# ScalarE's row loads, state loads and the sample weights' round trip through HBM, moved to other steps of a two-layer decoder kernel

## The chip, the core and the metric

The kernel runs on one core of a Trainium2 chip. It has no peer cores and no collectives. The metric is the time of one execution in microseconds; lower is better. Five engines take part: TensorE (PE), VectorE (DVE), ScalarE (ACT), GpSimd (POOL) and SyncE (SP), which only starts transfers. Transfers started by SP, ACT and POOL run on the same 16 DMA engines, in three queues that the profile calls q1 (SP), q10 (ACT) and q0 (POOL).

## The reference, cut to what matters

One inference step runs over 256 prompt tokens and 8 samples of 8 tokens, with width 1024, all in float32. There are two layers. Each has a mixer and a mixture of experts:

```python
u = x * (1 + scale(c)) + shift(c)            # scale, shift, gate come from c @ ada_w
x = LayerNorm(alpha * x + (1 + gate(c)) * f(u))
```

In layer 0, `f` is gated linear attention (GLA): it reads a recurrent state per sample (`state_gla`, 4 heads of 128x256) and writes the new one. In layer 1 it is forgetting attention over paged keys and values. Between them the shared keys and values are computed from `x * (1 + scale_kv) + shift_kv`. The mixture routes each token to 8 of 64 experts, adds one shared expert, and weighs the results:

```python
idx, w = route(u)                            # 8 experts and 8 weights a token
y = sum_k w[k] * swiglu(u, exp[idx[k]]) + swiglu(u, shared)
```

## The kernel before, in words

Each engine has its own program, written out by hand; semaphores tie them together. No planner sets the order: it is the order of the lines in each engine's block.

**GLA stage.** It goes over three token tiles `t` = 0, 1 (128 prompt tokens each) and 2 (64 sample tokens). PE runs, per tile, decay products (L2287 to L2290), a 512-column gate product (L2182), transposes, the attention product (L2309), the output and state products (L2316, L2320), and between them eleven or so `ada` products (L2204) that make the modulation vectors; each of these needs a 2 MB weight load by SP (L663) into one of two slots, so a load starts only when the product two before its own has been read out. ACT copies from PSUM for each of these steps: L1121 (`w_in_out`), L1179 and L1188 (the transposed queries, which PE's L2309 waits for), L1208 and L1211 (root mean square of the output). ACT also starts the eight loads of sample states (`load_state(b)`, L1160, 512 KB each, in pieces of 1 KB): 0 to 4 in tile 0 ahead of L1121, and 5 to 7 in tile 1 behind the store of the prompt's state (L1202) and ahead of L1208. PE reads state `b` in tile 2.

**Experts stage**, once per layer. 64 experts `e` pass through three slots of the ring: SP loads 2 MB of gate and up weights (L689) when the gate product of expert `e - 3` is done, and 1 MB of down weights (L695) when its down product is done. PE runs per expert: gate and up (L2456), transposes of the next expert's rows (L2448), a transpose of the hidden values (L2463), down (L2468). ACT does, in `one(e, s, i)`, a copy of the last expert's result (L1276) and the SiLU (L1282); DVE multiplies (L1872), which PE's L2463 waits for. POOL gathers and scatters rows. ACT and DVE are in order, so what stands ahead of `one` on ACT delays that expert.

Groups `i` of three experts, from `SHARED_FROM` = 7 (expert 21) to `SHARED_TO` = 16 (expert 48), also carry the shared expert in nine parts (`shared_part`: L2429, L2435, L2442 on PE; L1257, L1261, L1265 on ACT). Around them ACT has more to start:

- ahead of group 7, in layer 0 only, `load_modulation(2, 1, "kv")`: scale and shift rows for the keys and values (L1049 and L1050, a 512 KB broadcast and 256 KB each), and `w_small` (L1300, 32 KB in pieces of 32 bytes);
- in group 7, the store of the sample tokens' weights `w8` to HBM (L1306, 2 KB), and in group 8 a wait for this store and then the reload in another layout, `w8_halves` (L1310), read by DVE at expert 43 (L1829);
- ahead of group 16, `load_gate`: the gate rows and two LayerNorm rows (L1049, L1050, L1064 twice; 1.8 MB).

DVE folds the LayerNorm rows into the scale and shift rows (`fold_norm`, L1542 to L1544) behind experts 50 and 51 of layer 0.

Of the kernel before, what the change touches and what calls it, by code (L numbers as in the profile page):

```python
# [14 lines left out]
D = 1024  # L15
KT = D // P
# [3 lines left out]
SHARED_FROM = 7  # L20
# [187 lines left out]
def hybrid_trunk_step(nc, W, O):  # L208
# [18 lines left out]
    with ctx:  # L227
# [806 lines left out]
        def _(act):  # L1034
# [128 lines left out]
            for t in range(3):  # L1163
# [7 lines left out]
                               ACT.Exp).then_inc(signal("e_end_ready"), 1)  # L1171
                if t == 0:
                    wait(act, "la_ready", 3)
                    for b in range(5):
                        load_state(b)
                w_in_out(GLA_FIRST, t)
                wait(act, "qdT_full", t + 1)
                bank3 = psum[3][:, :].rearrange("p (h n) -> p h n", h=GH)
# [7 lines left out]
                    src = bank3[:, :, 0:64].rearrange("p h (g j) -> p h g j", g=8)  # L1186
                run.settle()
                act.copy(diag, src).then_inc(signal("qdT_ready"), 1)  # L1188
                if t == ST:
                    for n in range(ST):  # L1190
                        gate_out(n)
                    for b in range(DB):
                        if b == 1:
                            w_in_out(GLA_FIRST + 1, t)
                            gate_out(t)
                        wait(act, "sup_ready", b + 1)
                        act.dma_start(O["gla_sample"][0, b].rearrange("h d e -> d h e"),
                                      state[b].rearrange("p (h e) -> p h e", h=GH))\
                           .then_inc(sem(f"state_stored{b}"), 16)
# [12 lines left out]
                   .then_inc(signal("rms_ready"), 1)  # L1212
                if t < ST:
                    w_in_out(GLA_FIRST + 1, t)
            turned_tile("gla_o", 0)
            turned_tile("gla_o", 1)
            u_ready(act, "gla_o", 2)
# [51 lines left out]
            def experts(l):  # L1269
# [24 lines left out]
                with act.Fori(1, SHARED_FROM) as i:  # L1294
                    for s in range(3):
                        one(i * 3 + s, s, i)
                if l == 0:
                    wait(act, "weighed", 1)
                    load_modulation(2, 1, "kv")
                    act.dma_start(w_small[:, :, 0:FH], W["kv_w_rest"][0].rearrange("p (c n) -> p c n", c=KT))\  # L1300
                       .then_inc(sem("router_loaded"), 16)
                for i in range(SHARED_FROM, SHARED_TO):
                    shared_part(l, *shared_step(i))
                    if i == SHARED_FROM:
                        wait(act, "weighed", l + 1)
                        act.dma_start(w8_d.rearrange("(p h) k -> p (h k)", h=2), w8[0:DB * DT, 2, :])\  # L1306
                           .then_inc(sem("w8_stored"), 16)
                    elif i == SHARED_FROM + 1:
                        act.wait_ge(sem("w8_stored"), 16 * (l + 1))
                        act.dma_start(w8_halves[:, :], w8_d).then_inc(sem("w8_halved"), 16)  # L1310
                    for s in range(3):
                        one(i * 3 + s, s, 0)
                load_gate(2 * l + 1)
                with act.Fori(SHARED_TO, 20) as i:
                    for s in range(3):
                        one(i * 3 + s, s, i)
                for e in range(60, 64):
# [176 lines left out]
        def _(dve):  # L1494
# [339 lines left out]
            def experts(l):  # L1834
# [57 lines left out]
                for e in range(15, 60):  # L1892
# [14 lines left out]
                    elif e == 49:  # L1907
                        wait(dve, "over_turned", l + 1)
                        index_rows(run, slice(NE, BLOCKS * NE), psum[6][:, 0:(BLOCKS - 1) * NE])
                        dve.nop().then_inc(signal("over_placed"), 1)  # L1910
                    elif e in (50, 51) and l == 0:
                        fold_norm(1, 2, e - 50)
                    elif e > 56:
                        if e == 57:
                            dve.wait_ge(sem("gate_loaded"), 16 * 4 * (2 * l + 2))
                            wait(dve, "sh_out", 3 * l + 3)
                        keep(e - 57)
# [898 lines left out]
```

## Time and profile before

| what | value |
|---|---|
| median of 3 runs | 1989.26 us (1988.98 to 1990.42) |
| the profiled execution, its own time | 1986.65 us |
| its span in the trace | 1985.1 us |
| PE busy | 1612.7 us (81%) |
| DVE, POOL, ACT busy | 628.3, 334.1, 278.6 us |
| DMA, mean over the span | 340 GB/s |
| HBM read, written | 651.03 MB, 46.94 MB |

The span is what the trace covers; the execution's own time is 1.55 us longer, and the median of the runs 2.61 us above that. Times below are microseconds from the start of the span. In rows of the timeline the number in brackets is how long the engine sat idle ahead of that group, and what ended it. "issue" there means that the engine waited for nothing that the profile shows. ACTq is ACT's sequencer: its rows are the transfers that ACT starts, with the time that the start itself took.

### The profile page before, as it was taken

How to read it: one execution, taken by the hardware profiler on the slowest of the kernel's cores; microseconds unless marked ns; L12 is line 12 of the kernel's file. 1: busy time of each engine (PE TensorE's matmuls, PEld its weight loads, DVE VectorE, ACT ScalarE, POOL GpSimd, SP SyncE). 2: the span in 40 equal slices, each digit the busy share in tenths (PEclk: the TensorE clock that was granted, in tenths of full speed). 3: DMA queues.
4: the chain of work that ended last, by engine and by line, in shares of the span. 5: the costliest groups of instructions: out<-in, count | busy, mean ns of one | idle time of the engine just before them, and what ended most of it. 6: DMA issues, size and time to landing. Idle time of an engine off the chain costs nothing. (4 is left out here: it accounts for less than half of the span.)

```text
span 1985.1 us, 32240 instructions
## 1 busy us (share of the span) xinstructions
PE 1612.7 (81%) x12465; PEld 987.1 (50%) x12466; DVE 628.3 (32%) x1718; ACT 278.6 (14%) x609; POOL 334.1 (17%) x411
## 2 busy tenths in 40 slices
PE   6997989587768998777799877786887899887775
PEld 4455655354434555443466655544544555544442
DVE  1112246511403332221421244447213233321225
ACT  0221221011001111010012122211010111110110
POOL 3000100122212222221000100000222222222220
PEclk8998999799989999998889898887999999999997
DMA  9479874699998999997844399995899999999965
GB/s 348 185 266 358 311 290 159 264 424 423 424 353 318 394 422 421 412 422 317 367 146 177 106 376 369 372 362 201 341 424 423 409 420 405 422 419 407 410 273 242
DMA packets 113861, 674.03 MB, mean 340 GB/s; under 512 B 26679, under 2 KB 39095, under 8 KB 73300
## 3 DMA queue, kind: packets, MB, share of 16 engines
q1 hardware_dynamic: 66736, 571.24, 71.5%
q10 hardware_dynamic: 21236, 54.92, 7.7%
q0 software_dynamic: 25776, 46.27, 6.4%
q8 instruction: 82, 1.34, 0.3%
q14 instruction: 31, 0.25, 0.0%
HBM read 651.03 MB, written 46.94 MB: 352 GB/s over the span
## 5 line engine op out<-in xcount | busy, mean ns | idle before, releaser
L2456 PE MATMUL bank<-ring,work 128*64 128x256 f32 x4128 | 483.4, 387 | 94.2 <-DMA ring<-in_exp_w 91.1
L2456 PEld LDWEIGHTS bank<-ring,work 128*64 128x64 f32 x4128 | 328.2, 139 | 285.6 <-issue 101.2
L2468 PE MATMUL bank<-ring,work 128*64 128x512 f32 x1032 | 254.6, 611 | 63.7 <-DVE work L1874 60.4
L887 POOL DMA_INDIRECT work<-u_d,work x128 | 130.9, 1023 | 784.0 <-DVE work L1842 460.4
L1842 DVE COPY work<-work 128x1 int32<-128x1 int32 (+1 forms) x128 | 19.3, 153 | 661.9 <-ACT work L1282 661.1
L2182 PE MATMUL bank<-ring,uT 128*128 128x512 f32 (+1 forms) x768 | 219.3, 500 | 3.2 <-DMA ring<-in_fox_w_o 2.3
L2182 PEld LDWEIGHTS bank<-ring,uT 128*128 128x128 f32 (+1 forms) x768 | 104.8, 168 | 112.0 <-issue 98.7
L894 POOL DMA_INDIRECT pair_d<-work x128 | 132.4, 1035 | 116.0 <-issue 68.6
L2468 PEld LDWEIGHTS bank<-ring,work 128*64 128x64 f32 x1032 | 74.5, 138 | 153.1 <-issue 148.8
L1276 ACT COPY work<-bank 128x512 f32<-128x512 f32 x128 | 75.0, 586 | 399.7 <-PE bank L2468 370.9
L2448 PE MATMUL bank<-ident,work 128*128 128x128 f32 x516 | 97.5, 312 | 11.9 <-DMA work<-u_d,work 11.9
L1282 ACT ACTIVATE work<-bank 128x128 f32<-128x128 f32 x128 | 35.5, 277 | 506.5 <-PE bank L2456 506.5
L2448 PEld LDWEIGHTS bank<-ident,work 128*128 128x128 f32 x516 | 72.5, 209 | 62.3 <-issue 62.3
L1839 DVE COPY work<-bank 128x512 f32<-128x512 f32 x128 | 87.1, 681 | 1.3 <-PE bank L2448 1.3
L2463 PE MATMUL bank<-ident,work 128*128 128x128 f32 x129 | 42.7, 331 | 41.4 <-DVE work L1872 32.4
L2600 PE MATMUL bank<-uT,ring 128*128 128x320 f32 x256 | 73.0, 448 | 0.0
L2204 PE MATMUL bank<-ring,cT 128*32 128x128 f32 x1792 | 63.8, 304 | 9.4 <-DMA ring<-in_ada_w 8.4
L2204 PEld LDWEIGHTS bank<-ring,cT 128*32 128x32 f32 x1792 | 55.4, 123 | 17.9 <-DMA ring<-in_ada_w 10.0
L2600 PEld LDWEIGHTS bank<-uT,ring 128*128 128x128 f32 x256 | 50.4, 198 | 22.2 <-issue 3.2
L1874 DVE COPY work<-bank 128x128 f32<-128x128 f32 x128 | 37.3, 291 | 54.3 <-PE bank L2463 54.3
L869 POOL DMA_DIRECT2D mod_d<-ada_out x24 | 17.2, 716 | 210.1 <-DVEq L1512 205.4
L2463 PEld LDWEIGHTS bank<-ident,work 128*128 128x128 f32 x129 | 18.0, 139 | 66.7 <-DVE work L1872 65.5
(372 smaller groups left out, 1515.1 us busy)
## 6 DMA issues: line engine op xcount, KB each, us to landing
ring<-in_exp_w SPq DMA_DIRECT2D x128, 2048.0 KB, 21.1
ring<-in_exp_w SPq DMA_DIRECT2D x128, 1024.0 KB, 20.4
ring<-in_ada_w SPq DMA_DIRECT2D x24, 2048.0 KB, 11.7
ring<-in_cache_k SPq DMA_DIRECT2D x64, 512.0 KB, 14.5
ring<-in_cache_v SPq DMA_DIRECT2D x64, 512.0 KB, 15.9
ring<-in_gla_w_in SPq DMA_DIRECT2D x6, 2048.0 KB, 17.3
ring<-pair_d ACTq DMA_DIRECT2D x6, 2048.0 KB, 21.9
ring<-in_kv_w_mod SPq DMA_DIRECT2D x4, 2048.0 KB, 10.6
```

The lines of the kernel that those rows point to most:

```text
L887: pool.indirect_dma_start(out=xg[:, s, :], out_offset=None, in_=u_d, in_offset=bass.IndirectOffsetOnAxis(ap=xi[:, s:s + 1], axis=0), bound ...
L894: pool.indirect_dma_start(out=pair_d, out_offset=bass.IndirectOffsetOnAxis(ap=yi[:, s:s + 1], axis=0), in_=y_sb[:, s, :], in_offset=None, ...
L1276: act.copy(y_sb[:, s, :], psum[3 + s][:, :]).then_inc(sem("y_ready"), 1)
L1839: dve.tensor_copy(xT[:, s, :], psum[3 + s][:, :]).then_inc(sem("xT_ready"), 1)
L1874: dve.tensor_copy(hT[:, s, :], psum[s][:, 2 * P:3 * P]).then_inc(sem("hT_ready"), 1)
L2182: ins = mm(out, uT[:, c, t0:t0 + r], ring_pair(unit)[:, c, cols], start=(c == 0), stop=(c == KT - 1), skip_group_check=(t == ST))
L2204: ins = mm(psum[ada_banks(n).bank(n)][32 * i:32 * i + 32, 0:P], cT[:, c, :], ring_pair(unit)[:, c, i * P:(i + 1) * P], start=(c == 0), sto ...
L2448: ins = pe.transpose(psum[3 + s][:, j * P:(j + 1) * P], xg[:, s, j:512:4], ident[:, :])
L2456: ins = mm(psum[s][64 * c:64 * c + 64, 0:2 * P].rearrange("p (a n) -> p a n", a=2), xT[:, s, j * P + 64 * half:j * P + 64 * half + 64], gu ...
L2463: pe.transpose(psum[s][:, 2 * P:3 * P], hs[:, s, :], ident[:, :]).then_inc(event, 1)
L2468: ins = mm(psum[3 + s][64 * c:64 * c + 64, :], hT[:, s, 64 * f:64 * f + 64], w[:, f, c * 512:(c + 1) * 512], start=(f == 0), stop=(f == 1) ...
L2600: ins = mm(psum[lin.bank(job)][:, 0:TOK], ring_pair(unit)[:, c, i * P:(i + 1) * P], uT[:, c, :], start=(c == 0), stop=(c == KT - 1))
```

## The change

All of it is on ACT, but for `fold_norm` on DVE. State loads 0 and 1 go to the end of tile 0, loads 2 to 4 to tile 1 behind L1188; 5 to 7 stay. In the experts, the `w8` store comes first; scale rows, shift rows and `w_small` follow it, one behind each expert of group 7 (layer 0). The wait for the store and the reload go from group 8 to group 11 (expert 33), in both layers. The rows of `load_gate` go out one part ahead of each of experts 48, 49 and 50, in both layers; group 16 is written out for this. `fold_norm` goes behind experts 53 and 54.

```diff
                 if t == 0:
                     wait(act, "la_ready", 3)
-                    for b in range(5):
-                        load_state(b)
                 w_in_out(GLA_FIRST, t)
...
                 act.copy(diag, src).then_inc(signal("qdT_ready"), 1)
+                if t == 1:
+                    for b in range(2, 5):
+                        load_state(b)
...
                 if t < ST:
                     w_in_out(GLA_FIRST + 1, t)
+                if t == 0:
+                    for b in range(2):
+                        load_state(b)
...
-                if l == 0:
-                    wait(act, "weighed", 1)
-                    load_modulation(2, 1, "kv")
-                    act.dma_start(w_small[:, :, 0:FH], W["kv_w_rest"][0].rearrange("p (c n) -> p c n", c=KT))\
-                       .then_inc(sem("router_loaded"), 16)
+                def load_next(s):
+                    if s == 0:
+                        load_mod(2, mscale, "scale_kv", 1, sem("mod_loaded"))
+                    elif s == 1:
+                        load_mod(2, mshift, "shift_kv", 1, sem("mod_loaded"))
+                    else:
+                        act.dma_start(w_small[:, :, 0:FH], W["kv_w_rest"][0].rearrange("p (c n) -> p c n", c=KT))\
+                           .then_inc(sem("router_loaded"), 16)
+
                 for i in range(SHARED_FROM, SHARED_TO):
                     shared_part(l, *shared_step(i))
                     if i == SHARED_FROM:
                         wait(act, "weighed", l + 1)
                         act.dma_start(w8_d.rearrange("(p h) k -> p (h k)", h=2), w8[0:DB * DT, 2, :])\
                            .then_inc(sem("w8_stored"), 16)
-                    elif i == SHARED_FROM + 1:
+                    elif i == SHARED_FROM + 4:
                         act.wait_ge(sem("w8_stored"), 16 * (l + 1))
                         act.dma_start(w8_halves[:, :], w8_d).then_inc(sem("w8_halved"), 16)
                     for s in range(3):
                         one(i * 3 + s, s, 0)
-                load_gate(2 * l + 1)
-                with act.Fori(SHARED_TO, 20) as i:
+                        if i == SHARED_FROM and l == 0:
+                            load_next(s)
+                for s in range(3):
+                    if s == 0:
+                        load_mod(2 * l + 1, mgate, "gate_m", l, sem("gate_loaded"))
+                    else:
+                        w = (W["ln_g"], W["ln_b"])[s - 1]
+                        act.dma_start(ln[:, s - 1, :], row(w[l, 1], D)).then_inc(sem("gate_loaded"), 16)
+                    one(SHARED_TO * 3 + s, s, 0)
+                with act.Fori(SHARED_TO + 1, 20) as i:
...
-                    elif e in (50, 51) and l == 0:
-                        fold_norm(1, 2, e - 50)
+                    elif e in (53, 54) and l == 0:
+                        fold_norm(1, 2, e - 53)
```

## Rows read from the trace of the kernel before

**Rows 1.** The page, the chain that ended last: shares of the span by engine.

```profile
DMA 21%; PE 17%; DVE 4%; SPq 2%; issue 1%; ACT 1%; ACTq 0%; DVEq 0%; POOLq 0%
```

**Rows 2.** PE's L2463, experts 20 to 63: layer 0, then layer 1.

```profile
L2463 PE MATMUL bank<-ident,work x44: 327/328/475, 539.9 to 929.5; 128*128 128x128 f32 x44
...
L2463 PE MATMUL bank<-ident,work x44: 327/328/332, 1561.8 to 1929.5; 128*128 128x128 f32 x44
```

**Rows 3.** PE's waits in these two stretches (total, times, longest): layer 0, then 1.

```profile
PE bank L2456 <- DMA ring<-in_exp_w: 27.2, 18, 5.5
PE bank L2463 <- DVE work L1872: 24.6, 8, 15.5
...
PE bank L2456 <- DMA ring<-in_exp_w: 31.7, 25, 5.2
...
PE bank L2463 <- DVE work L1872: 1.5, 6, 0.7
```

**Rows 4.** Stretches: us, busy PE, PEld, DVE, ACT, POOL, then clock, DMA share, GB/s.

```profile
440.00:540.00 100.00, 77.22 (x532) 42.83 (x532) 28.28 (x95) 9.94 (x24) 22.48 (x22) 1.00 1.01 424
539.93:929.47 389.54, 313.58 (x2094) 183.87 (x2094) 107.39 (x335) 42.02 (x99) 87.98 (x86) 0.96 0.95 388
1561.80:1929.50 367.70, 310.42 (x2094) 182.93 (x2094) 100.42 (x329) 42.21 (x99) 86.55 (x84) 1.00 0.97 400
```

**Rows 5.** ACT's timeline, layer 0, experts 20 to 24.

```profile
541.63 0.61 ACTq L1300 DMA_DIRECT2D w_small<-in_kv_w_rest  x1
...
549.82 10.53 ACTq L1306 DMA_DIRECT2D w_d<-w  x1
...
599.32 0.58 ACT L1276 COPY work<-bank 128x512 f32<-128x512 f32 x1 [18.18 <-DMA w_d<-w]
```

**Rows 6.** The same store in layer 1, ACT's timeline.

```profile
1571.70 0.49 ACTq L1306 DMA_DIRECT2D w_d<-w  x1
```

**Rows 7.** From issue to landing: the two `w8` stores (L1306), then `w_small` (L1300).

```profile
DMA to landing us min/median/max: 6.8/27.9/49.1
...
DMA to landing us min/median/max: 55.2/55.2/55.2
```

**Rows 8.** ACT's timeline in the GLA stage, tiles 0 and 1.

```profile
156.23 16.97 ACTq L1160 DMA_DIRECT2D ln<-in_state_gla  x2
173.25 0.58 ACT L1121 COPY work<-bank 128x512 f32<-128x512 f32 x1 [17.05 <-issue]
...
230.97 7.67 ACTq L1160 DMA_DIRECT2D work<-in_state_gla  x3
238.69 0.38 ACT L1208 ACTIVATE mshift<-bank 128x256 f32<-128x256 f32 x1 [26.13 <-issue]
```

**Rows 9.** PE's timeline in the GLA stage.

```profile
174.99 2.08 PE L2309 MATMUL bank<-mshift,mgate 128*128 128x128 f32 x8 [9.97 <-ACT work L1188]
177.00 3.64 PE L2204 MATMUL bank<-ring,cT 128*32 128x128 f32 x64
...
184.53 1.74 PE L2204 MATMUL bank<-ring,cT 128*32 128x128 f32 x56
...
213.52 1.16 PE L2309 MATMUL bank<-mshift,mgate 128*128 128x128 f32 x8
...
222.96 1.95 PE L2204 MATMUL bank<-ring,cT 128*32 128x128 f32 x64 [0.82 <-DMA ring<-in_ada_w]
...
242.91 2.38 PE L2182 MATMUL bank<-ring,uT 128*64 128x256 f32 x20 [0.45 <-ACT work L1121]
```

**Rows 10.** Issue to landing, `ada` loads: four from 180.7 to 201.2, three from 225.0 to 239.7.

```profile
DMA to landing us min/median/max: 8.0/8.5/8.7
...
DMA to landing us min/median/max: 9.9/10.5/10.7
```

**Rows 11.** Issue to landing, the three state loads of tile 1.

```profile
DMA to landing us min/median/max: 13.0/20.0/26.2
```

**Rows 12.** SP's timeline: `ada` load that the product at 184.53 reads.

```profile
165.08 0.33 SPq L663 DMA_DIRECT2D ring<-in_ada_w  x1
```

## The prediction

> **What bounds the kernel now.** I began with the page. The chain that ended last gives DMA 21% and PE 17% [rows 1], so no single engine sets the end, and the question is asked stage by stage: does ACT stand in front of PE or of the weight loads where the change touches it?
>
> The two experts stages came next, since they are the same program on the same amount of weights. From expert 20 to expert 63, PE's L2463 takes 389.6 us in layer 0 and 367.7 us in layer 1 [rows 2]. The 21.9 us between them splits with PE's waits and its busy time: L2463 waits 24.6 us for DVE's product in layer 0 and 1.5 in layer 1; against that, the waits for expert weights are 27.2 and 31.7 us [rows 3]; PE is busy 313.58 and 310.42 us [rows 4]. That is +23.1, -4.5 and +3.2, together 21.8. So layer 0 loses some 22 us that layer 1 does not, and of this 4.5 had been taken back by waiting less for weights.
>
> ACT's timeline names the place. The start of the `w8` store at 549.82 takes 10.53 us, and ACT's next copy but three waits 18.18 us for that store [rows 5]. In layer 1 the same start takes 0.49 us [rows 6]. From issue to landing the store takes 49.1 us in layer 0 and 6.8 in layer 1; `w_small`, issued 8 us ahead of it in layer 0 alone, takes 55.2 [rows 5, 7]. The store lands right behind the five transfers ahead of it. DVE's L1872 waits for ACT, L2463 for DVE, the ring's slots for PE: while ACT stands, everything does.
>
> In the GLA stage, PE sits idle 9.97 us ahead of L2309, for ACT's L1188 [rows 9]. ACT was busy starting the last two of five state loads: 16.97 us for the two, and L1121 waited 17.05 us on nothing but that [rows 8].
>
> **The change part by part: the experts of layer 0.** What is removed is the store behind the bulk loads. It now goes first, with nothing ahead, as in layer 1: I take layer 1's 0.49 us and 6.8 us [rows 6, 7]. The wait for it stands at expert 33, twelve experts of some 7 us behind the store, so it is free. What is moved: four row starts and `w_small` go behind experts 21 to 23. A start takes about 0.6 us [rows 5], and ACT is busy 42.02 of 389.54 us, idle 7.9 us an expert [rows 4]; two starts an expert hide there. If that cover were gone the five would cost 3 us. The bytes are not removed: scale and shift rows are 1.57 MB, at 424 GB/s [rows 4] 3.7 us of all DMA engines. Layer 1 has none of this, so it is added to its time. Layer 1 moves 400 GB/s on average, not 424 [rows 4], so there are gaps that could take it; some lie at the stage's end where they do not help. Between 0 and 3.7 us I take the middle, 1.9. The sum for this stage is 21.9 - 1.9 = 20.0 us, ends 18.2 and 21.9.
>
> A rule of the Trainium skill bears on this. Its page "DMA: Bandwidth & Descriptors", section "Issuing engines are not separate DMA queues", says that transfers of all issuing engines end up on the same 16 DMA engines and interleave, so that spreading them saves only the sequencer's time. By it the rows still cost their full share, and the sum for the stage would be 18.2 us instead of 20.0. The 400 GB/s leaves room for either.
>
> **Layer 1, the gate rows and the fold: 0.** The `w8` wait had no length in layer 1. The 1.8 MB of `load_gate` move with the same total in both layers, in a stretch where the weights run at 424 GB/s or near it; four starts of about 0.5 us lie in ACT's idle time, now in three places. `fold_norm` is three DVE operations, moved by three experts; DVE is busy 107.39 of 389.54 us, idle 6.4 us an expert [rows 4], and nothing is added. The reload of `w8` goes out at expert 33, and DVE reads it at expert 43, some 70 us later. If the bursts cost something of their own, spreading could gain a microsecond; I count none.
>
> **The GLA stage.** Removed: the 9.97 us idle. What follows it also ran slowly: L2309 took 2.08 us against 1.16 in tile 1, and the `ada` product 3.64 against 1.95 [rows 9], which is half the rate, right behind an idle PE. That is 0.9 + 1.7 = 2.6 more. Together 12.6.
>
> Against this, three terms. First, the `ada` load issued at 165.08 [rows 12] is read at 184.53 [rows 9]. Pulled 12.6 us forward, the product comes 6.9 us after the load's start, and such a load takes 8.0 to 8.7 us where no state loads run [rows 10]: 1.1 to 1.8 us of new wait, say 1.6. Second, loads 2 to 4 now start in tile 1, where PE already waited 0.82 us for an `ada` load [rows 9]. Where four 512 KB transfers of ACT ran beside them, `ada` loads took 9.9 to 10.7 us instead of 8.0 to 8.7 [rows 10]: 2 us more. I take 2.0, with 0 and twice that, 4.0, as ends, since two such loads can be hit. Their own starts are hidden: ACT has nothing to do until the prompt's state is ready, which was 18.5 of the 26.13 us of idle ahead of L1208 (26.13 - 7.67) [rows 8]. Third, the group at the end of that gap (L1202 and loads 5 to 7) now finds a fuller queue. Before, its last three starts took 7.67 us [rows 8], with three transfers out ahead of the last. A load lands 13.0 to 26.2 us after its issue [rows 11]; loads 2 to 4 have 18 us, so one of them may still be out, with 26.2 - 18 = 8.2 us to go. ACT's L1208 comes later by 0 to 8.2 us, and PE follows at once, for it already waited 0.45 us for ACT there [rows 9]. I take 2.5, as the last of three lands nearer 20 than 26. The sum is 12.6 - 1.6 - 2.0 - 2.5 = 6.5 us; the ends are 12.6 - 1.8 - 4.0 - 8.2 = -1.4 and 12.6 - 1.1 = 11.5.
>
> Everything together is 20.0 + 6.5 = 26.5 us. From the profiled execution's own 1986.65 that is 1960.2, and from the median of the runs, 2.6 higher, 1962.8 us.
>
> **The rivals.**
>
> *The state loads only move their block.* The experts' 20.0 us come, the GLA stage gives 0 or so: L1208 in tile 1 is late by what tile 0 gained. For it: each start beyond three out took 7 us and more, and PE stands right behind ACT at 242.91 with 0.45 us. Against: 18 us between the two groups. Time 1989.3 - 20.0 = 1969.3.
>
> *A start still blocks in group 7.* `w_small`'s or the shift rows' start waits for room, as the `w8` store's did. Price: the first of the two stalls returns, 7.6 us of the 23.1 (L2463's longest wait, 15.5, is the second). For it: the same six transfers. Against: they now start over some 16 us, and five in a row did not block. Time 1962.8 + 7.6 = 1970.4.
>
> *States come too late.* Loads 2 to 4 are issued nearly 50 us later. If one landed after its sample's turn, PE would wait in tile 2. Load 2's new place was at about 212.5 (231 less the 18.5 us of gap) and tile 2's gate product, ahead of all samples, at 242.91 [rows 8, 9]: over 30 us, and the slowest state load took 26.2 [rows 11]. It decides only beyond that. With `w_small`'s 55.2 us [rows 7] in its place PE would wait up to 25 us: 1987.8 at worst. The Trainium skill, "DMA: Bandwidth & Descriptors", "Rules for kernel authors", asks for the reverse of this edit: issue early, wait late. By it this edit alone would lose; the 26.2 us speaks against.
>
> *Slower.* `fold_norm` waits on DVE, ahead of expert 54's product, for LayerNorm rows issued at expert 50 instead of 48. It has three experts of slack, about 25 us. Later than that, each microsecond stops DVE, PE and the ring. To undo 26.5 us the row must land 52 us after issue; to be 0.2% slower, 56. Only `w_small`, in 32-byte pieces, took 55.2; 4 KB rows have no reason to. Time with 57 us: about 1994.
>
> *No change.* Both stalls are covered by something else, such as the weights' rate. Layer 1 shows that it isn't so. Time 1989.3.
>
> **How the numbers follow.** Forecast 0.72; the block moves 0.16; a start still blocks 0.05; late states 0.03; slower 0.02; no change 0.02. The ends of the sum give 18.2 - 1.4 = 16.8 and 21.9 + 11.5 = 33.4 us, so 1972.5 and 1955.9; with half a microsecond or so for the runs' own spread and a little for the bursts I give 1955 to 1974, which takes in the first two rivals. 0.2%, or 4 us, is about what a measurement of this kernel can tell from no change. The cases that end more than 4 us below the median sum to 0.95 with two thirds of the late states, and the rest of those goes to no change, 0.03.
>
> **What the new profile would show.** Right: the `w8` store in layer 0 starts in about 0.5 us and lands in under 15; no wait of ACT for it; experts 20 to 63 of layer 0 take 368 to 371.5 us; L2463's waits for DVE fall from 24.6 to about 1.5, and those for weights rise to about 33; PE's idle ahead of L2309 in tile 0 is gone, with the granted clock at its full level behind it. Wrong: ACT's L1208 in tile 1 idle for more than 10 us on starts; a start of more than 2 us in group 7; a wait for a state load in tile 2; DVE waiting for LayerNorm rows in layer 0's experts. The forecast fails if the GLA stage gives nothing, or if layer 0's weights run into a limit that layer 1 does not meet.

## The result, and the profile after

| | median (range), runs | ratio to before | profiled execution: own time, span |
|---|---|---|---|
| before | 1988.83 us (1983.45 to 1993.01), 9 | | 1986.65, 1985.1 us |
| changed | 1976.46 us (1973.42 to 1984.31), 9 | 0.9944, interval 0.9927 to 0.9962 | 1976.83, 1975.1 us |

The change makes the kernel faster by 12.4 us in the medians and 9.8 us in the profiled executions. The forecast was 26.5 us faster (1962.8 us, range 1955 to 1974): right in sign, but the gain is less than half of it, and the median lies outside the range.

Where the 10.0 us of span went can be read by cutting both traces at the first transpose of hidden values of an expert (L2463 before, L2479 after). Experts are counted from 0; all times are microseconds. Each stretch is one execution, the profiled one.

| stretch | before | changed | difference | predicted |
|---|---|---|---|---|
| start to layer 0's expert 0 | 380.5 | 375.1 | -5.5 | -6.5 |
| layer 0, experts 0 to 20 | 159.4 | 159.6 | +0.2 | 0 |
| layer 0, experts 20 to 24 | 60.6 | 41.7 | -18.9 | |
| layer 0, experts 24 to 48 | 195.4 | 204.1 | +8.7 | |
| layer 0, experts 48 to 63 | 133.6 | 136.3 | +2.8 | |
| layer 0, experts 20 to 63, sum | 389.5 | 382.1 | -7.4 | -20.0 |
| between the layers' experts | 472.0 | 472.3 | +0.3 | 0 |
| layer 1, experts 0 to 63 | 527.9 | 529.6 | +1.7 | 0 |
| rest | 55.6 | 56.4 | +0.8 | 0 |

The table names the miss at once. By expert 24 the kernel was 5.5 - 0.2 + 18.9 = 24.2 us ahead. Over the next 39 experts it gave back 11.5 of it.

**The stalls are gone, as forecast.** ACT's timeline of the changed kernel, layer 0, expert 21 on (columns: start, duration, what, and in brackets the idle time ahead):

```profile
544.52 0.50 ACTq L1314 DMA_DIRECT2D w_d<-w  x1
545.12 0.59 ACT L1280 COPY work<-bank 128x512 f32<-128x512 f32 x1 [0.22 <-issue]
548.13 0.28 ACT L1286 ACTIVATE work<-bank 128x128 f32<-128x128 f32 x1 [2.42 <-PE bank L2472]
548.19 0.37 ACTq L1049 DMA_DIRECT2D mscale<-mod_d  x1
548.59 0.65 ACTq L1050 DMA_DIRECT2D mscale<-mod_d  x1
...
555.13 0.36 ACTq L1049 DMA_DIRECT2D mshift<-mod_d  x1
555.52 0.63 ACTq L1050 DMA_DIRECT2D mshift<-mod_d  x1
...
562.02 0.61 ACTq L1307 DMA_DIRECT2D w_small<-in_kv_w_rest  x1
```

The store's start takes 0.50 us where it took 10.53, and the copy behind it waits 0.22 us; the 18.18 us wait for the store [rows 5] has no successor. The store lands in 6.9 us, not 49.1 [rows 7].

**What took their place.** PE's waits in experts 20 to 63 of the changed kernel (total, times, longest), layer 0 and then layer 1:

```profile
PE bank L2472 <- DMA ring<-in_exp_w: 42.4, 26, 5.4
...
PE bank L2479 <- DVE work L1888: 0.8, 5, 0.2
```

```profile
PE bank L2472 <- DMA ring<-in_exp_w: 31.7, 24, 4.4
...
PE bank L2479 <- DVE work L1888: 0.7, 4, 0.2
```

The wait for DVE fell from 24.6 to 0.8 us, but the wait for weights rose from 27.2 to 42.4 [rows 3], not to the 33 that I had named. Layer 1, which I had used as the template for layer 0, has 31.7. So 15.2 of 23.8 us turned into waits for weights.

The stretches of the changed kernel show the same from the DMA side (columns as in [rows 4]): layer 0 in three parts, all of it, and layer 1.

```profile
534.63:576.30 41.67, 36.01 (x215) 22.77 (x215) 5.61 (x21) 4.11 (x10) 8.16 (x8) 0.92 0.97 374
576.30:780.42 204.12, 177.37 (x1209) 106.68 (x1209) 67.24 (x226) 25.17 (x59) 49.13 (x48) 1.00 1.00 412
780.42:916.76 136.34, 100.72 (x671) 55.16 (x671) 34.56 (x88) 12.94 (x30) 30.68 (x30) 0.97 0.94 377
534.63:916.76 382.13, 314.10 (x2093) 184.61 (x2093) 107.42 (x335) 42.21 (x99) 87.97 (x86) 0.98 0.98 396
1549.41:1918.74 369.33, 312.11 (x2093) 184.47 (x2094) 100.44 (x329) 42.21 (x99) 86.55 (x84) 0.99 0.97 398
```

For layer 0 the DMA share rises from 0.95 [rows 4] to 0.98, and between experts 24 and 48 it is 1.00. Between those experts no more time can be had by keeping PE or ACT from stalling. Finer slices of the kernel before, around its two stalls, show what the stalls were worth:

```profile
556.00:562.00 6.00, 0.35 (x1) 0.18 (x1) 0.35 (x2) 0.77 (x2) 0.00 (x0) 0.52 1.00 358
562.00:570.00 8.00, 7.53 (x42) 3.73 (x42) 0.95 (x3) 0.62 (x2) 2.05 (x2) 0.72 0.73 261
...
590.00:600.00 10.00, 0.00 (x0) 0.00 (x0) 0.00 (x0) 0.68 (x2) 0.00 (x0) 0.50 0.45 192
600.00:610.00 10.00, 8.38 (x48) 4.47 (x50) 4.29 (x15) 0.95 (x3) 2.47 (x3) 0.80 0.54 166
```

While PE stood in the first stall, the DMA engines were full (1.00): they filled the ring's slots and carried the rows. They were idle only for 0.27 x 8 = 2.2 us behind it. In the second, longer stall they ran dry, with 0.55 x 10 + 0.46 x 10 = 10.1 us idle. That is 12.3 us of idle DMA time for 23.1 us of PE's wait, and even of that not all came back.

**The GLA stage.** PE's timeline of the changed kernel, the places of [rows 9] and the new waits:

```profile
162.81 1.95 PE L2220 MATMUL bank<-ring,cT 128*32 128x128 f32 x64 [0.53 <-DMA ring<-in_ada_w]
164.69 1.16 PE L2325 MATMUL bank<-mshift,mgate 128*128 128x128 f32 x8
...
167.52 1.96 PE L2220 MATMUL bank<-ring,cT 128*32 128x128 f32 x64 [1.67 <-DMA ring<-in_ada_w]
...
174.41 1.96 PE L2220 MATMUL bank<-ring,cT 128*32 128x128 f32 x64 [1.09 <-DMA ring<-in_ada_w]
...
203.57 1.16 PE L2325 MATMUL bank<-mshift,mgate 128*128 128x128 f32 x8
...
215.75 3.31 PE L2220 MATMUL bank<-ring,cT 128*32 128x128 f32 x64 [3.57 <-DMA ring<-in_ada_w]
```

The 9.97 us idle is gone, and the attention product runs in 1.16 us instead of 2.08. In tile 1 it starts 213.52 - 203.57 = 10.0 us sooner. Then PE waits 3.57 us for an `ada` load, and the product behind takes 3.31 instead of 1.95 us. The wait of 0.53 us ahead of the first attention product is no new one: the same product waited 0.70 us in the kernel before. ACT's timeline there:

```profile
189.37 1.37 ACTq L1160 DMA_DIRECT2D work<-in_state_gla  x2
...
202.03 0.38 ACTq L1160 DMA_DIRECT2D mgate<-in_state_gla  x1
202.44 1.08 ACTq L1160 DMA_DIRECT2D ln<-in_state_gla  x2
...
225.41 6.40 ACTq L1160 DMA_DIRECT2D work<-in_state_gla  x3
231.86 0.38 ACT L1209 ACTIVATE mshift<-bank 128x256 f32<-128x256 f32 x1 [29.25 <-issue]
```

The five moved starts block nobody; the last group takes 6.40 us for its three (before 7.67, [rows 8]). The `ada` load that PE waits for was started by SP at 203.70, beside loads 2 to 4, and landed in 12.0 us, where the earlier ones of [rows 10] took 8.0 to 8.7.

### The profile page after: what moved, and what is told of

It is laid out like the page before. It is cut to its first block and busy times, and to the rows that moved or that the text cites. A ratio compares the mean times of both kernels' runs of the same rounds, so it can differ in the third digit from the quotient of the medians.

```text
span 1975.1 us, 32229 instructions
## 1 busy us (share of the span) xinstructions
PE 1612.6 (82%) x12465; PEld 987.4 (50%) x12466; DVE 628.5 (32%) x1718; ACT 278.6 (14%) x609; POOL 334.1 (17%) x411
## 5 line engine op out<-in xcount | busy, mean ns | idle before, releaser
L887 POOL DMA_INDIRECT work<-u_d,work x128 | 130.9, 1022 | 778.1 <-DVE work L1858 423.2
L2464 PEld LDWEIGHTS bank<-ident,work 128*128 128x128 f32 x516 | 72.3, 209 | 62.1 <-issue 62.1
L2616 PEld LDWEIGHTS bank<-uT,ring 128*128 128x128 f32 x256 | 50.5, 199 | 22.1 <-issue 3.2
L2479 PE MATMUL bank<-ident,work 128*128 128x128 f32 x129 | 42.4, 329 | 18.4 <-DVE work L1888 9.2
L1525 DVE TENSOR_TENSOR ada_out<-bank,ada_bias 128x128 f32<-128x128 f32 x28 | 8.2, 292 | 138.3 <-PE bank L2220 134.4
```

The lines of the kernel that those rows point to most:

```text
L887: pool.indirect_dma_start(out=xg[:, s, :], out_offset=None, in_=u_d, in_offset=bass.IndirectOffsetOnAxis(ap=xi[:, s:s + 1], axis=0), bound ...
L2464: ins = pe.transpose(psum[3 + s][:, j * P:(j + 1) * P], xg[:, s, j:512:4], ident[:, :])
L2479: pe.transpose(psum[s][:, 2 * P:3 * P], hs[:, s, :], ident[:, :]).then_inc(event, 1)
L2616: ins = mm(psum[lin.bank(job)][:, 0:TOK], ring_pair(unit)[:, c, i * P:(i + 1) * P], uT[:, c, :], start=(c == 0), stop=(c == KT - 1))
```

## The experiments

Each kernel was timed beside the kernel before on the same chip; between the kernels the chips can differ. In the diffs "before" or "changed" says from which kernel it starts. The ratio is always to the kernel before. "e0" is the time of layer 0's expert 0 (the whole GLA stage lies ahead of it), "20-63" the length of layer 0's experts 20 to 63, "between" the stretch between the layers' experts.

| kernel | median us | ratio, interval | e0 | 20-63 | between |
|---|---|---|---|---|---|
| before | 1988.7 to 1990.3 | | 380.5 | 389.5 | 472.0 |
| changed | 1976.46 | 0.9944, 0.9927 to 0.9962 | 375.1 | 382.1 | 472.3 |
| states_only | 1984.61 | 0.9982, 0.9963 to 1.0001 | 373.8 | 390.5 | 468.2 |
| store_first | 1978.98 | 0.9937, 0.9920 to 0.9953 | 380.3 | 382.7 | 476.3 |
| gates_burst | 1974.04 | 0.9915, 0.9898 to 0.9931 | 375.9 | 381.6 | 472.5 |
| late_reload | 1978.17 | 0.9950, 0.9937 to 0.9963 | 381.8 | 383.7 | 474.0 |
| small_early | 1977.04 | 0.9941, 0.9920 to 0.9962 | 375.6 | 381.9 | 469.9 |
| rows_tail | 1971.77 | 0.9904, 0.9881 to 0.9927 | 374.6 | 381.5 | 470.3 |
| rows_end | 1972.08 | 0.9912, 0.9878 to 0.9946 | 378.1 | 374.2 | 477.0 |
| rows_62 | 1975.36 | 0.9932, 0.9915 to 0.9948 | 374.8 | 376.9 | 477.6 |
| states_sooner | 1972.60 | 0.9926, 0.9901 to 0.9951 | 372.9 | 381.6 | 474.3 |
| best_spread | 1973.37 | 0.9926, 0.9909 to 0.9942 | 370.9 | 376.7 | 475.6 |
| best_burst | 1971.36 | 0.9914, 0.9896 to 0.9932 | 372.2 | 376.8 | 475.8 |
| end_sooner | 1968.72 | 0.9903, 0.9887 to 0.9920 | 370.3 | 373.8 | 477.5 |

A look down the columns tells what a number is good for. Layer 0's 20-63 repeats within about 1 us among kernels that have the same transfers there. "e0" is less exact: the seven kernels with the changed kernel's state loads reach it at 373.8 to 378.1 us, the three with those of before at 380.3 to 381.8. "Between", which few of the edits touch, spreads from 468 to 476 by itself, and the medians with it. So the arguments below rest on the stretch that an edit touches, and the medians only say which sign the whole has.

### Taking the change apart

**states_only** (from before): the state loads' move alone.

```diff
                 if t == 0:
                     wait(act, "la_ready", 3)
-                    for b in range(5):
-                        load_state(b)
...
+                if t == 1:
+                    for b in range(2, 5):
+                        load_state(b)
...
+                if t == 0:
+                    for b in range(2):
+                        load_state(b)
```

> The kernel before with the state loads alone moved, nothing else. Both theories of the experts stage say that the 5.5 us by which the changed kernel reached its first expert are due to this part: first L2463-like transpose of layer 0 about 5.5 us sooner than before. From there the kernel is the one before: experts 20 to 63 of layer 0 again 389.5 us, and the whole 5.5 us (4.5 to 6.5) faster than before. If the gain of this part is lost again behind PE's run of the experts, the whole is less than 3 us faster.

Measured: e0 6.7 us sooner, 20-63 longer by 1.0 us. The GLA stage's part is real and stands by itself. The whole is not clear: the ratio of 0.9982 is 3.6 us, with an interval that holds both no change and 7 us.

**store_first** (from before): only the order in the experts; the rows stay in one burst, right behind the store.

```diff
-                if l == 0:
-                    wait(act, "weighed", 1)
-                    load_modulation(2, 1, "kv")
-                    act.dma_start(w_small[:, :, 0:FH], ...).then_inc(sem("router_loaded"), 16)
...
                            .then_inc(sem("w8_stored"), 16)
+                        if l == 0:
+                            load_modulation(2, 1, "kv")
+                            act.dma_start(w_small[:, :, 0:FH], ...).then_inc(sem("router_loaded"), 16)
```

> The kernel before with the w8 store alone put ahead of the row loads, which still go out in one burst in group 7; wait for the store still in group 8, gate rows still in one burst. Theory of bytes (layer 0's experts are limited by what the 16 DMA engines must move, busy 371 to 374 us in both kernels, so only their idle time can be gained): experts 20 to 63 of layer 0 take 380 to 383 us, as in the changed kernel, and the whole is 7 to 10 us faster than before. Theory of layer 1 (my prediction: without the stall layer 0 is layer 1 plus 2 us, and spreading or the small pieces cost the rest): 370 to 375 us, 15 to 19 faster.

Measured: 20-63 takes 382.7 us, against 382.1 of the whole change. Putting the store first gives all that the experts gain. Neither the distance of the reload nor the spreading of the rows adds anything that shows. The same six transfers go out here in one burst with the store first, and none of their starts takes more than 0.88 us; so the number of transfers on their way alone is not what blocked the store.

**gates_burst** (from changed): the gate rows in one go ahead of expert 48, as before.

```diff
-                for s in range(3):
-                    if s == 0:
-                        load_mod(2 * l + 1, mgate, "gate_m", l, sem("gate_loaded"))
-                    else:
-                        w = (W["ln_g"], W["ln_b"])[s - 1]
-                        act.dma_start(ln[:, s - 1, :], row(w[l, 1], D)).then_inc(sem("gate_loaded"), 16)
-                    one(SHARED_TO * 3 + s, s, 0)
-                with act.Fori(SHARED_TO + 1, 20) as i:
+                load_gate(2 * l + 1)
+                with act.Fori(SHARED_TO, 20) as i:
```

> The changed kernel with the gate rows in one burst ahead of expert 48 again. In the changed kernel experts 48 to 63 lost 1.9 us in layer 1 and up to 3 in layer 0 against before. If the spreading did that: experts 20 to 63 of layer 1 take 367.6 us instead of 369.3, those of layer 0 380 to 381 instead of 382.1, and the whole is 3 us faster than the changed kernel. If the loss is from run to run, both stay within 0.5 us.

Measured: 20-63 of layer 0 is 381.6 us (changed 382.1), experts 48 to 63 of layer 1 take 131.8 us (changed 133.1, before 131.3). That looked like a microsecond lost by spreading; the pair best_spread and best_burst below says the opposite (130.9 spread, 133.3 burst). Among the kernels that spread the rows the same stretch takes from 130.7 (states_sooner) to 133.1 us, so no difference shows.

### Where the experts' gain went

My theory from here on: in layer 0's experts the DMA engines are the bound. A stall of PE is worth only the time for which they ran dry, and each byte in that stretch costs its full time. The rival is the prediction's own: a stall is worth its length, and the rest is something particular to the rows' new place.

**late_reload** (from before): one line; the first stall stays, the second goes.

```diff
-                    elif i == SHARED_FROM + 1:
+                    elif i == SHARED_FROM + 4:
```

> The kernel before with one edit: the wait for the store and the reload go from group 8 to group 11 (expert 33), in both layers; rows, store, states stay where they were. The second stall of layer 0 (ACT waiting for the store, PE held 15.5 us) is gone, the first (the store's start, 10.5 us) stays. Theory of bytes (in layer 0 the weights are set by what the DMA engines can carry, and a stall is only worth the time in which they had nothing to do): the engines of the kernel before stood idle for about 18 of the 389.5 us of experts 20 to 63, about 10 of them in the second stall, so these experts take 382 to 386 us. Theory of the stall's length (my prediction's): they take 389.5 - 15.5 = 374 us.

Measured: 383.7 us. The store's start still blocks:

```profile
551.29 10.99 ACTq L1306 DMA_DIRECT2D w_d<-w  x1
562.38 0.58 ACT L1276 COPY work<-bank 128x512 f32<-128x512 f32 x1 [10.71 <-issue]
```

Taking away 15.5 us of stall gave 5.8 us, and PE's waits in 20-63 say why: weights from 27.2 up to 35.7 us.

```profile
PE bank L2456 <- DMA ring<-in_exp_w: 35.7, 23, 5.4
...
PE bank L2463 <- DVE work L1872: 9.2, 5, 8.1
```

The first stall, 8.1 us long here, is worth 383.7 - 382.7 = 1.0 us, by the difference to store_first. That is no more than this stretch differs between kernels with the same transfers. So the order of the store, which I had read as the cause of both stalls, matters little as long as the reload is late; and the rival of the stall's length (374 us) is refuted.

**small_early** (from changed): `w_small` loaded ahead of the experts.

```diff
+                if l == 0:
+                    act.dma_start(w_small[:, :, 0:FH], ...).then_inc(sem("router_loaded"), 16)
...
-                    else:
-                        act.dma_start(w_small[:, :, 0:FH], ...).then_inc(sem("router_loaded"), 16)
```

> The changed kernel with one edit: w_small (32 KB in pieces of 32 bytes) is loaded ahead of layer 0's experts instead of behind expert 23. Theory of bytes: 1024 small pieces cost the DMA engines little (some 9 ns each over 16 engines, 0.6 us), so experts 20 to 63 of layer 0 stay at 381.5 to 382.1 us and experts 24 to 48 near 204. Rival: the small pieces hold up the weights' transfers beside them, as the long landing of w_small (55 us) may mean; then experts 24 to 48 fall by 2 to 4 us and the whole with them.

Measured: 381.9 us, against 382.1. The thousand pieces of 32 bytes are long on their way (46.4 us in the changed kernel) but cost the weights nothing.

**rows_end** (from changed, with small_early's edit): scale and shift rows behind layer 0's last expert, the folds behind the combine's `ada` additions.

```diff
                     for s in range(3):
                         one(i * 3 + s, s, 0)
-                        if i == SHARED_FROM and l == 0:
-                            load_next(s)
...
                 y_out(NE - 1, 0, stored_before(NE - 1, 0, 0))
+                if l == 0:
+                    for s in range(2):
+                        load_next(s)
...
-                    elif e in (53, 54) and l == 0:
-                        fold_norm(1, 2, e - 53)
...
             for n in OVER_ADA:
                 add_ada(n)
+            for side_of in range(2):
+                fold_norm(1, 2, side_of)
```

> The changed kernel with the scale and shift rows for the keys and values (1.57 MB with the broadcasts) loaded behind the last expert of layer 0 instead of behind experts 21 and 22, the two folds of the LayerNorm rows behind the combine's additions, and w_small ahead of layer 0's experts. Theory of bytes: the rows leave the stretch in which the DMA engines are always busy and land in one in which they are busy for half the time; experts 20 to 63 of layer 0 fall from 382.1 to 375 to 377 us and the whole by 4 to 7 us against the changed kernel. Rival 1: the rows are not the cause, experts 20 to 63 stay at 381 to 382. Rival 2: the rows now come too late, VectorE waits for them ahead of the keys' modulation, the stretch between the layers grows by as much as the experts gain.

Measured: 20-63 falls to 374.2 us. Against small_early, which differs only in these rows and their folds, that is 7.7 us for 1.57 MB, about twice what the bytes take at 424 GB/s. It repeats: end_sooner has 373.8 us. Most of it lies where the rows were: experts 20 to 24 take 35.6 us instead of 41.8, the same 35.6 as in layer 1. The two kernels' DMA queues in this stretch (columns: packets, MB, share of the 16 engines' time), changed first, then rows_end:

```profile
DMA packets 21187, 151.15 MB, mean 396 GB/s; under 512 B 6150, under 2 KB 6150, under 8 KB 10344
...
q1 hardware_dynamic: 12088, 131.61, 83.6%
q0 software_dynamic: 6792, 13.64, 9.6%
q10 hardware_dynamic: 2290, 5.66, 4.2%
```

```profile
DMA packets 19706, 149.44 MB, mean 399 GB/s; under 512 B 5060, under 2 KB 5060, under 8 KB 8869
...
q1 hardware_dynamic: 12082, 131.53, 84.9%
q0 software_dynamic: 6790, 13.63, 9.7%
q10 hardware_dynamic: 818, 4.05, 3.1%
```

ACT's queue q10 gives back 4.2% of 382.1 less 3.1% of 374.2, 4.4 us; the weights in q1 move the same bytes in 319.5 and 317.7 us, 1.8 less; the remaining 1.7 us are mostly idle time. So the rows cost the engines more time than their bytes suggest, and slow the weights a little beside them.

In this kernel most of the gain was lost again, in the stretch between the layers (477.0 us). PE's timeline:

```profile
941.46 3.64 PE L2221 MATMUL bank<-ring,cT 128*32 128x128 f32 x64 [11.71 <-DMA ring<-in_ada_w]
```

The rows (started 918.29 to 920.55) travel with two `ada` loads, started 918.23 and 919.29. The second takes 22.1 us to land, against 14.1 in small_early, and PE waits 11.7 us for an `ada` load, against 2.3. The combine's first product behind it (L2571) comes 38.6 us after expert 63, against 32.4: 6.2 us of the 7.7. The third outcome on record, VectorE waiting for the rows, did not come; the loss came through another load.

**rows_tail** (from changed, with small_early's edit): the same rows behind expert 60, one fold on each side of the additions.

```diff
                 for e in range(60, 64):
                     one(e, e % 3, 0)
+                    if e == 60 and l == 0:
+                        for s in range(2):
+                            load_next(s)
```

> The changed kernel with w_small loaded behind the routing of layer 0, scale and shift rows loaded behind expert 60, and the fold behind the overflow block. The rows' 1.57 MB leave the stretch that is limited by bytes and fall in the idle DMA time at its end. Theory of bytes: experts 20 to 63 of layer 0 fall from 382.1 by the 5 us of DMA time that the row queue took there, and by what w_small's pieces cost the weights, to 375 to 378; the whole 4 to 7 us faster than the changed kernel. Theory of layer 1: all the rest of layer 0's excess is these rows, so 368 to 370 us, 12 to 14 us faster. If the rows are late at the end, DVE waits for them ahead of the combination and the gain goes.

Measured: experts 20 to 48 take 239.0 us instead of 245.8, and experts 48 to 63 take 142.5 instead of 136.3. What one part gains the other pays, and both ranges on record for this stretch (375 to 378 and 368 to 370) missed its 381.5. The median, 1971.77 us, is better than that; this profile has a short stretch between the layers (470.3 us), and I can't say how much of it is the edit. PE's timeline at expert 62:

```profile
900.95 5.65 PE L2473 MATMUL bank<-ring,work 128*64 128x256 f32 x32 [6.47 <-DMA ring<-in_exp_w]
```

**rows_62** (from changed, as rows_end but behind expert 62):

```diff
                     if e == NE - 2:
+                        if l == 0:
+                            for s in range(2):
+                                load_next(s)
                         wait(act, "over_ready", l + 1)
```

> The kernel with the row loads behind layer 0's last expert, with one difference: the scale and shift rows go out behind expert 62, ahead of the overflow's weight load. Theory (only idle DMA time can take bytes for nothing): behind expert 60 they held up the last expert weights (11.5 us of stall, experts 48 to 63 at 142.5 us), behind expert 63 they held up an ada load (11.7 us wait, stretch between the layers 477 us). Behind expert 62 the last weights are 9 us on their way and the ada loads not started: experts 20 to 63 of layer 0 take 374 to 377 us, the stretch between the layers 468 to 473 us, the whole 5 to 8 us less than the changed kernel. Rival: one of the two collisions remains and the gain is under 3 us.

Measured: 376.9 us, as expected, but "between" is 477.6 and not 468 to 473. The place that I had taken for free is not free either: the rows go ahead of the overflow expert's 3 MB, which now take 22.2 us to land instead of 13.2, and PE waits for those.

```profile
926.21 5.33 PE L2473 MATMUL bank<-ring,work 128*64 128x256 f32 x32 [11.29 <-DMA ring<-in_exp_w]
```

In three places at the end of layer 0's experts, the rows met three different transfers that PE needs. The changed kernel has idle DMA time there (shares of 0.70 and 0.73, next to last column), but that didn't mean that a load could be added for nothing:

```profile
910.00:925.00 15.00, 9.15 (x51) 4.28 (x47) 0.87 (x5) 1.45 (x3) 2.08 (x3) 0.89 0.70 258
925.00:940.00 15.00, 10.86 (x153) 6.67 (x156) 1.48 (x4) 0.86 (x2) 2.10 (x3) 0.88 0.73 290
```

### The state loads

**states_sooner** (from changed): loads 2 to 4 ahead of `w_in_out` in tile 1.

```diff
+                if t == 1:
+                    for b in range(2, 5):
+                        load_state(b)
                 w_in_out(GLA_FIRST, t)
...
                 act.copy(diag, src).then_inc(signal("qdT_ready"), 1)
-                if t == 1:
-                    for b in range(2, 5):
-                        load_state(b)
```

> The changed kernel with state loads 2 to 4 started ahead of the transposed queries' copy in tile 1 (at about 196 us) instead of behind it (202 us). Theory: these three loads share the DMA engines with the ada load that SyncE starts at 203.7 us and hold up its landing (12.0 us against 9.5 to 10.7 of others), for which TensorE waits 3.57 us at 215.75 and then runs at half clock. Sooner by six us they are further ahead: the wait falls to 0 to 2 us and the first expert comes 1 to 4 us sooner (375.1 to 371 to 374). Rival: they collide with the ada load started at 191 us instead, or their starts block ACT ahead of the copy; the first expert comes at 375 us or later.

Measured: e0 at 372.9 us, 2.2 sooner. This understates it, since this execution was 1.7 us late before the edit takes hold. From the attention product of tile 0 to expert 0, the four kernels with this edit take 205.8 to 206.5 us, and the seven with the changed kernel's order 209.1 to 212.1: about 4 us. PE's timeline of this kernel:

```profile
215.01 1.96 PE L2220 MATMUL bank<-ring,cT 128*32 128x128 f32 x64 [1.11 <-DMA ring<-in_ada_w]
```

The wait fell from 3.57 to 1.11 us and the product behind it runs in 1.96 instead of 3.31 us; the `ada` load lands in 9.5 instead of 12.0 us. Together that is 2.5 + 1.4 = 3.8 us. So the collision with that load was the second `ada` term of the sum.

### The parts together

**best_spread** is rows_62 with states_sooner's edit; **best_burst** has gates_burst's edit as well; **end_sooner** is rows_end with states_sooner's edit. They have no lines of their own.

> The same, and state loads 2 to 4 ahead of the transposed queries' copy in tile 1. If the two gains are independent, another 2 us less: first expert at 372 to 373 us, the whole about 1967 us.

> The same as the one before, and the gate rows in one go ahead of expert 48 again, as in the kernel before the change. Theory: spreading these rows is worth nothing, since the same bytes pass through the same full DMA engines: within 1 us of the spread version, experts 48 to 63 of layer 1 at 130.7 to 133 us in both. Rival: the burst delays or the spread delays by 1 to 2 us (layer 1's experts 48 to 63 took 131.3 before and 133.1 in the changed kernel).

> The kernel with the scale and shift rows behind layer 0's last expert, with state loads 2 to 4 ahead of the transposed queries' copy in tile 1 as well. Its parts measured 0.9912 and 0.9926 of the kernel before, the changed kernel 0.9944. If they add up: ratio about 0.9895 (0.9912 less 0.0018), near 1968 us; first expert at 371 to 373 us, experts 20 to 63 of layer 0 at 374 to 375 us, the stretch between the layers at 475 to 477 us. Rival: the parts share one gain (their intervals overlap) and the ratio stays at 0.991.

Measured: best_spread 1973.37 us, short of the 1967 expected since rows_62 was itself short; best_burst 1971.36 us, with an interval that overlaps. Layer 0's experts differ by 0.1 us, and layer 1's 48 to 63 take 130.9 spread and 133.3 burst. Spreading the gate rows makes no difference that these runs can show. end_sooner reached 1968.72 us, ratio 0.9903 (0.9887 to 0.9920). Its interval lies below that of the changed kernel (0.9927 to 0.9962): it beats both kernels, by about 20 us and 8 us. Its 373.8 us in 20-63 and e0 at 370.3 are both parts' gains in full; "between", 477.5, is what it pays.

## Why the prediction was wrong, step by step

**The failed step: "21.9 - 1.9" for the experts of layer 0.** I took layer 1 as what layer 0 becomes without its stalls, and charged the difference in transfers at 1.9 us. The runs put 382.1 - 367.7 = 14.4 us in its place: the rows cost 7.7 us (small_early against rows_end), 0.2 us is the rest between changed and small_early, and 6.5 us remain in rows_end's 374.2. Of these, 1.1 us is the difference between one layer 1 and another: rows_end's own takes 368.8 us. The last 5.4 us can be placed. Rows_end's experts 24 to 48 and 62 to 63, layer 0 first and layer 1 behind it (columns as in [rows 4]):

```profile
573.11:776.12 203.01, 177.49 (x1208) 106.55 (x1209) 67.23 (x226) 25.17 (x59) 49.12 (x48) 1.00 1.00 413
903.37:911.73 8.36, 5.93 (x41) 3.35 (x42) 1.24 (x4) 0.86 (x2) 1.03 (x1) 1.00 0.80 310
...
1584.38:1785.28 200.90, 177.00 (x1209) 106.93 (x1209) 67.22 (x226) 25.17 (x59) 49.15 (x48) 1.00 1.00 416
1909.93:1917.58 7.65, 5.94 (x42) 3.35 (x42) 1.24 (x4) 0.86 (x2) 0.98 (x1) 1.00 0.16 65
```

Experts 24 to 48 differ by 2.1 us, 48 to 62 by 2.6 and the last one by 0.7; 20 to 24 do not differ. The overflow expert's 3 MB, which layer 1 lacks, start at 904.37, in the last slice, where layer 1's DMA engines are nearly idle (0.16), so they can have no more than that 0.7. In experts 24 to 48 both layers have a DMA share of 1.00, and POOL's queue q0 (the gathers and scatters) moves 7.75 MB in layer 0 and 7.21 in layer 1, with 10.0% and 9.4% of the engines' time: 1.4 of the 2.1 us. No run moved these transfers, so their price is worked out, not shown, and the cause of the rest stays open. They were in the trace of before as well (q0: 13.64 against 13.02 MB from expert 20 to 63), and I didn't look for them. With 14.4 in place of 1.9 the stage's term is 7.5 us, against 7.4 measured.

**What was wrong in the reasoning.** The balance of PE's waits (+23.1, -4.5, +3.2) was right as bookkeeping and wrong as a forecast. It says where PE waited, not what would bound it next. I had written that 4.5 us "had been taken back by waiting less for weights", and should have asked why PE waits for weights at all in a stretch at 424 GB/s with a DMA share of 1.01 [rows 4]. There the stage has one resource that is full, and the sum must be made in its time: what the engines carry, and for how long they stand idle. That sum could have been made blind. The share for the stretch was 0.95 of 389.5 us, so at most 0.05 x 389.5 = 19.5 us of idle time were to be had, in which layer 1's own idle share, 0.03 x 367.7 = 11.0 us, mostly at the stage's end, is contained: 8.5 us of gain, against 7.4 measured. That it comes so close is in part luck. The slices around the two stalls hold 12.3 us of idle time, and the cap of 19.5 alone would hardly have lowered a forecast of 20.0. The busy tenths of the DMA engines in 40 slices show where the idle time lies, in layer 0 of the kernel before and then in its layer 1:

```profile
DMA  9979953999979999999999999999999999999967
```

```profile
DMA  9899999998999999999999999999999999999961
```

**The price of the rows.** I had set it at their bytes, 3.7 us, and rows_end shows 7.7. The forecast chose the middle between 0 and that 3.7, and the true value lay outside both ends. Spreading the gate rows was worth nothing that shows. The page "DMA: Bandwidth & Descriptors" of the Trainium skill, section "Issuing engines are not separate DMA queues", has all transfers interleave on the same 16 engines. The runs agree: 20-63 takes 376.7 us in best_spread and 376.8 in best_burst.

**The GLA stage: 6.5 us, measured 5.5 (changed) and 6.7 (states_only).** The first term, 12.6 us, holds: the attention product of tile 0 runs in 1.16 us right behind its predecessor. The new waits of tile 0 are 1.67 + 1.09 = 2.8 us, not 1.6. The 1.09 is the wait that I had priced; the 1.67 stands ahead of the product before it, whose load (started at 151.79, landed 15.7 us later) I had not looked at. The collision in tile 1 cost a wait of 3.57 where 0.82 had been, and 1.36 us of slower product: 4.1 us, at the upper end of 4.0 and not the 2.0 taken. The third term, a fuller queue for loads 5 to 7, was 0 instead of 2.5: the three starts took 6.40 us. By these terms 12.6 - 2.8 - 4.1 = 5.7. That the forecast of 6.5 lies so near is partly luck: the errors of size in the three terms nearly cancelled.

**Layer 1, gate rows and fold: 0.** Layer 1's experts took 1.7 us more, but best_spread with the same code has 367.6 us for 20 to 63, as before, where the changed kernel has 369.3. It is scatter. No wait of DVE for LayerNorm rows appeared.

**The rivals.** "The state loads only move their block": no. ACT's L1209 in tile 1 does stand behind 29.25 us of idle time, but only 6.8 us of that are starts. "A start still blocks in group 7": no, the longest is 0.65 us. "States come too late": no, there is no wait for a state in tile 2. "Slower" and "No change": no. The case that came is named only in the prediction's last sentence, "layer 0's weights run into a limit that layer 1 does not meet". I gave it no price and no chance, and the range of 1955 to 1974 left it out.

**The signs.** Right: the store's start and landing, ACT's wait, PE's idle ahead of the attention product, and the granted clock behind it (1.00 from 165 to 181 us, where it was 0.50 to 0.61). Wrong: experts 20 to 63 at 382.1, not 368 to 371.5 us; waits for weights at 42.4, not 33 us.

## What to carry to other kernels

In this kernel a stall in a stretch whose DMA engines are nearly always busy was worth at most the time in which they ran dry. So take (1 - DMA share) x length of the stretch as a cap on what removing stalls can give, and take off the idle time that the stretch keeps anyway, before any balance of waits. A sister stage is a template only if its transfers are the same; compare bytes and packets by queue over the same stretch first. And moving a load costs what it collides with at the new place, which a mean DMA share doesn't show: look for the transfers in flight there that an engine will wait for.

## What the runs showed of the hardware that I had not expected

- The row loads (1.57 MB in 4 KB pieces from one row to many partitions) cost the stretch 7.7 us, about 200 GB/s, where the weights' queue q1 moves 131.61 MB in 319.5 us, 412 GB/s. Only 4.4 of the 7.7 us are time of the engines on ACT's own queue.
- The 2 KB store's start on ACT, behind four row loads and `w_small`, takes 10.53 us in the kernel before, 10.35 in states_only and 10.99 in late_reload. When it goes first, it takes 0.50 us, and the five behind it take 0.40 to 0.88 us each (store_first).
- `w_small`, 32 KB in pieces of 32 bytes, takes 46.4 to 59.4 us to land beside the weights, yet moving it out changed 20-63 by only 0.2 us. A long landing is no measure of what a transfer costs others.
